# Decoder layer on eight cores: two splits of one weight panel moved up, six key products moved up, and the last chunk's sums in banks of their own

## The edit

The high half of piece 2 of panel gg is made before ACT reads out the gate groups, and that of piece 3 before Abs; both came after Exp. Two of the eight k steps of key group 2 (six matmuls) come before the last row of prior tokens (t = 6) instead of after it. The down products of the last chunk go into three banks of their own, dl0 (512 columns), dl1 and dl2 (256 columns each), one after the other; dn0 and dn1 are complete one chunk earlier, and DVE adds them to x then, so that each of the three column parts gets one more addition at the end, of its own bank.

```diff
--- before.py
+++ after.py
@@ -145,6 +145,7 @@
            ("x2T1", 1), ("mq0", 2), ("mq1", 3), ("qT0", 6), ("mem6", 4), ("qT1", 7), ("sc0", 0), ("sc1", 1), ("mem7", 5),
            ("pT0", 2), ("pT1", 3), ("ov0", 6), ("ov1", 7), ("mo0", 2), ("mo1", 3), ("x3T0", 0), ("x3T1", 1)]
 GROUPS += [(f"gu{c}", 4 + c % 3) for c in range(NCH)] + [(f"hT{c}", c % 2) for c in range(NCH)] + [("dn0", 2), ("dn1", 3)]
+GROUPS += [("dl0", 7), ("dl1", 4), ("dl2", 6)]
 
 
 def bank_table():
@@ -650,6 +651,8 @@
                     key_group(0, range(0, 5) if t == 2 else range(5, KT))
                 if t in (4, 6):
                     key_group(1, range(0, 3) if t == 4 else range(3, KT))
+                if t == 6:
+                    key_group(2, range(0, 2))
                 pe.wait_ge(xt_hi, t + 1)
                 pe.wait_ge(xt_lo, t + 1)
                 wait_evacuated(pe, f"kT{t // 2}")
@@ -663,7 +666,7 @@
                         ins.then_inc(full(y), 1)
                 if t < TT - 2:
                     ins.then_inc(xn_used, 1)
-            key_group(2)
+            key_group(2, range(2, KT))
             wait_bank(pe, "S")
             for k in range(KT):
                 if k % 2 == 0:
@@ -896,18 +899,27 @@
                 wait_evacuated(pe, f"hT{c}")
                 last = c == NCH - 1
 
-                for f, n in [(f, n) for n in range(2) for f in range(2)] if last else [(f, n) for f in range(2) for n in range(2)]:
+                if last:
+                    for i, (_, first, end) in enumerate(OUT_PARTS):
+                        wait_bank(pe, f"dl{i}")
+                        for f in range(2):
+                            p = piece_of(f"dn{c}", f)
+                            split_ready(p)
+                            ins = three(bank(f"dl{i}")[:, 0:end - first], hidhi[c % 2][:, f, :], hidlo[c % 2][:, f, :],
+                                        w_hi_of(p)[:, first:end], w_lo_of(p)[:, first:end], f == 0, f == 1)
+                        ins.then_inc(full(f"dl{i}"), 1)
+                    return
+                for f in range(2):
                     p = piece_of(f"dn{c}", f)
                     split_ready(p)
-                    if c == 0 and f == 0:
-                        wait_bank(pe, f"dn{n}")
-                    cc = slice(n * HALF, (n + 1) * HALF)
-                    ins = three(bank(f"dn{n}"), hidhi[c % 2][:, f, :], hidlo[c % 2][:, f, :], w_hi_of(p)[:, cc], w_lo_of(p)[:, cc],
-                                c == 0 and f == 0, last and f == 1)
-                    if last and f == 1:
-                        ins.then_inc(full(f"dn{n}"), 1)
-                    if not last and n == 1:
-                        ins.then_inc(w_used, 1)
+                    for n in range(2):
+                        if c == 0 and f == 0:
+                            wait_bank(pe, f"dn{n}")
+                        cc = slice(n * HALF, (n + 1) * HALF)
+                        ins = three(bank(f"dn{n}"), hidhi[c % 2][:, f, :], hidlo[c % 2][:, f, :], w_hi_of(p)[:, cc], w_lo_of(p)[:, cc],
+                                    c == 0 and f == 0, c == NCH - 2 and f == 1)
+                        if n == 1:
+                            ins.then_inc(w_used, 1)
 
 
             token_out("gu0", "x3", "b", range(0, 4))
@@ -978,6 +990,7 @@
             for hf in range(2):
                 wait_full(act, f"lrT{hf}")
                 act.activation(lrt[:, hf * HALF:(hf + 1) * HALF], bank(f"lrT{hf}")[0:3 * RANK, :], ACT.Copy).then_inc(freed(f"lrT{hf}"), 1)
+            high("gg", 2, 1)
             for f in range(2):
                 for hf in range(2):
                     g = f"gate{f}{hf}"
@@ -989,13 +1002,13 @@
             act.activation(rrow[:], bank("rT")[0:TT, 0:P], ACT.Copy).then_inc(freed("rT"), 1)
             wait_evacuated(act, "rT")
             act.dma_start(rstd_row, rrow[:]).then_inc(row_written, 16)
+            high("gg", 3)
             for f in range(2):
                 for hf in range(2):
                     wait_evacuated(act, f"gate{f}{hf}")
             st.mark(act.activation(gt[:], pre[:], ACT.Abs))
             st.settle()
             st.mark(act.activation(gt[:], gt[:], ACT.Exp, scale=-1.0))
-            high("gg", 2)
             st.settle()
             act.activation(gt[:], gt[:], ACT.Ln, bias=1.0).then_inc(log_ready, 1)
             act.wait_ge(row_written, 16)
@@ -1628,10 +1641,14 @@
                     low(f"dn{n}")
                 if c + 2 < NCH:
                     low(f"gu{c + 2}")
-            for n, a, b in OUT_PARTS:
-                wait_full(dve, f"dn{n}")
-                dve.tensor_tensor(xres[:, a:b], xres[:, a:b], bank(f"dn{n}")[:, a - n * HALF:b - n * HALF],
-                                  ALU.add).then_inc(out_ready, 1)
+            dve.wait_ge(w_used, USED_COUNT[piece_of(f"dn{NCH - 2}", 1)])
+            for n in range(2):
+                a = n * HALF
+                st.mark(dve.tensor_tensor(xres[:, a:a + HALF], xres[:, a:a + HALF], bank(f"dn{n}"), ALU.add))
+            st.settle()
+            for i, (_, a, b) in enumerate(OUT_PARTS):
+                wait_full(dve, f"dl{i}")
+                dve.tensor_tensor(xres[:, a:b], xres[:, a:b], bank(f"dl{i}")[:, 0:b - a], ALU.add).then_inc(out_ready, 1)
 
 
 def lay_out(inputs):
```

## The computation

```python
h = rms_norm(x, mix_norm_w)
x = x + parallel_mixer(h, ...)            # gated linear attention (4 heads) and stick-breaking attention (8 heads)
h = rms_norm(x, xattn_norm_w)
x = x + memory_cross_attention(h, ...)    # 256 memory tokens, 4 heads
h = rms_norm(x, ffn_norm_w)
x = x + (silu(gate) * up) @ w_down        # gate, up = split(h @ w_gate_up), hidden width 2816

# gated linear attention: per-step log forget gate from 16 ranks
gk = log_sigmoid(gk_lr @ w_gk_up + b_gk) / 16
```

## The kernel as it stood

| | us |
|---|---|
| time, median of 3 runs | 393.62 (393.23 to 394.1) |
| time of the profiled execution | 393.48 |
| its span on the slowest core (core 3) | 391.7 |
| PE busy | 383.4 (98%) |
| DVE busy | 265.9 (68%) |
| ACT busy | 254.7 (65%) |
| share of PE in the chain that ended last | 94% |
| PE's waits for ACT, DVE and POOL, in the list of waits | 1.3 + 1.8 + 1.1 |
| PE's waits that the list puts down to "issue" | 0.9 |

### Its profile

How to read it: one execution, slowest core, us unless ns; L and a number is a source line. 1 busy time by engine, 2 the same in 40 slices (tenths; PEclk the granted TensorE clock), 3 DMA queues, 4 the chain that set the end, 5 groups by cost and what they waited for, 6 DMA issues and landing times.

```text
span 391.7 us, 5694 instructions; the slowest of 8 cores (389.0 to 391.7 us)
## 1 busy us (share of the span) xinstructions
PE 383.4 (98%) x2081; PEld 318.4 (81%) x2081; DVE 265.9 (68%) x331; ACT 254.7 (65%) x403; POOL 2.4 (1%) x15
## 2 busy tenths in 40 slices
PE   7999998999999999999999999999999999999996
PEld 7998876888989797887676777888887888888885
DVE  1675218853832356636999964986489999999863
ACT  4657777677722215045787899797587997776761
POOL 2000000000000000000000000000000000000000
PEclk9999999999999999999999999999999999999999
DMA  7997928566743222049943314999999999999901
GB/s 186 301 334 248 314 82 204 173 214 174 237 124 83 83 71 91 2 183 256 323 152 109 107 55 136 307 351 337 331 323 327 336 341 341 306 333 338 339 13 54
DMA packets 24442, 84.39 MB, mean 215 GB/s; under 512 B 2856, under 2 KB 4192, under 8 KB 24288
## 3 DMA queue, kind: packets, MB, share of 16 engines
q1 hardware_dynamic: 24256, 83.51, 66.1%
q10 hardware_dynamic: 160, 0.53, 0.8%
HBM read 83.50 MB, written 0.53 MB: 215 GB/s over the span
## 4 chain that ended last, share of the span: by engine, by line
PE 94%; ACT 2%; DMA 1%; issue 1%; DVE 1%; SPq 0%; ACTq 0%; DVEq 0%
PE ps_all L488 26%; PE ps_all L490 25%; PE ps_all L489 25%; PE ps_all L535 7%; PE ps_all L523 4%; PE ps_all L742 2%; PE ps_all L769 2%; DMA kgraw<-w_kg 1%; PE ps_all L871 1%; ACT pre L985 1%; PE ps_all L692 1%; ACT gt L995 0%; ACT gt L997 0%; ACT whi L938 0%; DVE wlo L1291 0%
## 5 line engine op out<-in xcount | busy, mean ns | idle before, releaser
L1291 DVE TENSOR_TENSOR wlo<-raw,whi 128x1024 fp32r<-128x1024 f32 x128 | 149.6, 1216 | 34.1 <-ACT whi L938 33.8
L938 ACT ACTIVATE whi<-raw 128x1024 fp32r<-128x1024 f32 x124 | 122.3, 1056 | 3.1 <-DMA raw<-weights 3.0
L488 PE MATMUL ps_all<-whi,hTb_hi 128*128 128x512 f32 x104 | 41.0, 394 | 0.0
L490 PE MATMUL ps_all<-wlo,hTb_hi 128*128 128x512 f32 x104 | 40.6, 391 | 0.0
L489 PE MATMUL ps_all<-whi,hTb_lo 128*128 128x512 f32 x104 | 40.5, 389 | 0.0
L488 PE MATMUL ps_all<-whi,xhi 128*128 128x512 f32 (+1 forms) x96 | 37.0, 385 | 1.8 <-DVE wlo L1291 1.8
L490 PE MATMUL ps_all<-wlo,xhi 128*128 128x512 f32 (+1 forms) x96 | 36.5, 381 | 0.0
L489 PE MATMUL ps_all<-whi,xlo 128*128 128x512 f32 (+1 forms) x96 | 36.5, 381 | 0.0
L488 PE MATMUL ps_all<-whi,mhi 128*128 128x512 f32 x64 | 27.2, 425 | 0.0
L488 PE MATMUL ps_all<-xhi,whi 128*128 128x512 f32 x64 | 25.5, 399 | 0.0
L490 PE MATMUL ps_all<-wlo,mhi 128*128 128x512 f32 x64 | 25.1, 392 | 0.0
(11 more groups left out here) (221 smaller groups left out, 742.4 us busy)
## 6 DMA issues: line engine op xcount, KB each, us to landing
raw<-weights SPq DMA_DIRECT2D x128, 512.0 KB, 12.3
xn<-x_n SPq DMA_DIRECT2D x15, 512.0 KB, 5.0
xraw<-x_t SPq DMA_DIRECT2D x7, 512.0 KB, 9.8
kgraw<-w_kg SPq DMA_DIRECT2D x8, 136.0 KB, 9.5
xn<-mem_n SPq DMA_DIRECT2D x2, 512.0 KB, 8.5
mraw<-mem_t SPq DMA_DIRECT2D x1, 1024.0 KB, 6.1
xraw<-x_t SPq DMA_DIRECT2D x2, 256.0 KB, 4.2
rb<-rstd_row ACTq DMA_DIRECT2D x1, 512.0 KB, 8.9
```

The costliest lines, as they stand in the source:

```text
L488: pe.matmul(dst, s_hi, m_hi, start=first, stop=False, skip_group_check=True)
L490: return pe.matmul(dst, s_hi, m_lo, start=False, stop=last, skip_group_check=True)
L938: act.activation(w_hi_of(p)[:], raw[RAW_SLOT[p][0]][:], ACT.Identity).then_inc(hi_made["act"], 1)
L1291: dve.tensor_tensor(w_lo_of(p)[:], raw[RAW_SLOT[p][0]][:], w_hi_of(p)[:].bitcast(F32), ALU.subtract).then_inc(lo_made["dve"], 1)
```

## On the chip

New time over old: 0.9932, so faster.

| | before | with the change |
|---|---|---|
| time, median | 393.76 us (8 runs, 392.54 to 395.5) | 391.24 us (5 runs, 390.02 to 392.32) |
| time of the profiled execution | 393.48 us | 391.77 us |
| its spans, by core | 389.0 to 391.7 us, mean 390.8 | 386.7 to 390.0 us, mean 388.1 |

The ratio of the times is 0.9932, with a 95% interval from 0.9907 to 0.9958: faster by 0.7%, some 2.7 us. Three more executions with the change took 403.4 to 404.3 us, in which two cores ran at a mean granted clock of 0.947; they are left out above, as in the ratio.

What follows compares the result with a forecast made beforehand. PE was taken to bound the kernel, busy for 98% of the span; gains of 1.6 + 0.9 + 0.3 = 2.8 us took 393.6 to 390.8 us. Predicted was 390.9 us, range 390.0 to 392.4 us.

Steps and rivals of the forecast that it cites:

- the freed bank: Behind gg: the next value group needs the bank ACT frees at 62.85 us, after Ln; 0.2 us taken for this.
- the second term: Before the last row of prior tokens: six matmuls, 1.37 us, fill PE's 0.89 us wait; 0.9 us gained, nothing new opens.
- the wait inside gg: In gg, PE's 1.78 us wait for the low half of piece 2 goes; 1.6 us gained after the bank's cost.
- The end: After the last matmul: one DVE addition instead of two (0.75 us together), narrow parts costing under 0.1 us; 0.3 us counted.
- Nothing was given back later: Rest of the kernel: it follows PE, since loads are released by PE; the whole 2.8 us stays gained.
- The strongest way to the other side: Freed time waited out at vs4 bank, tiles' loads, later y split; added waits, last chunk's order cost more: 394.5 us; slower 0.04.

## Afterwards

### Why the prediction was right, and where its terms were off

Forecast was 390.9 us (390.0 to 392.4) and faster, by three gains of 1.6, 0.9 and 0.3 us, of which the first already bore 0.2 us for a bank. Measured was a ratio of 0.9932, 2.7 us less, and a median of 391.24 us. The sum and the order of its terms were right. Within them the cost of the freed bank and the wait itself were both too small, and that these two cancelled was luck; the second term was read on one core and was too large for most.

**The main cause is the wait inside gg.** Before, TensorE stood still in the middle of panel gg, for 1.78 us by the profile of core 3, because ScalarE made the high half of piece 2 only after Abs and Exp of the gates. With the two splits moved up and nothing else, the kernel took 392.16 us, a ratio of 0.9954, and the stretch from the turned ranks to the turned decays fell from 26.22 to 24.56 us in the median. The forecast said 1.6 us for this; it was 1.66.

**The step that failed in it is that the freed bank costs 0.2 us.** The argument was that value group 4, behind gg, needs the bank from which ScalarE reads value group 2 after Ln, that this happens at 62.85 us, and that Ln moves up by 0.9 us; the 0.2 us was then taken and not worked out. 62.85 us is where that read-out starts on core 3; it lasts 0.66 us, so the bank was free at 63.51 us, 0.9 us before group 4 began (64.42 us). With the splits moved up and nothing else, Ln did move up by 0.94 us on a core without a late load, as forecast; but TensorE came to the bank 2.05 us earlier and not 1.8. Those three numbers leave 2.05 - 0.94 - 0.9, some 0.2 us; measured were 0.39 us, as the first matmul of group 4 came 0.28 us late and the next one another 0.11 us.

It cost more wherever loads came late, and the forecast had no term for that. ScalarE splits pieces 0 and 1 of gg ahead of the ranks, as before, and piece 2 now ahead of the gates, so each of these loads that lands late delays the gates, Ln and the bank. With the whole change, core 2 had to wait 0.85 us for the load of piece 2 before the gates could be read out, and lost 1.1 us at the bank; core 0, where the splits of the first two pieces and of piece 2 all waited for loads, lost 1.34 us, of which 1.07 us are listed as idle. On core 3 it was 0.66 us: the split of piece 1 waited for its load, the ranks were read out behind it, the gates' read-out began 3.30 us after the first transpose of the ranks instead of 3.01, and Ln moved up only from 11.93 to 11.26 us after it. The cleanest cores lost 0.35 to 0.40 us. With this bank read out before Abs, the same stretch was 24.14 us on seven of eight cores and the loss was gone.

The term came out right nevertheless, by luck, because the wait was taken too small by as much. The profile says 1.78 us idle, but from start to start the gap was 61.60 - 59.44 = 2.16 us where the pace is 0.23, and the next matmul came 0.31 us later instead of 0.23: 2.0 us in all. The idle time is counted from the modelled end of a matmul, 0.39 us after its start, so it tells about 0.2 us less than the wait cost. The stretches agree: 26.19 us on core 3 before, less 24.14 us with the bank freed early, is 2.05 us, and less the 0.39 us at the bank it is 1.66.

**The key products worked as told, but 0.9 us was the size of one core.** Six matmuls ahead of the last row of prior tokens filled the wait for its tile, and the 18 left after the row still hid the splits of y: from the start of the row to the first product of S it took 6.98 us instead of 8.41, with no wait at either end. But the gap ahead of that row (last matmul to first, from start to start) was 1.28 us on the core that was read and 0.22, 0.22, 0.22, 0.40, 0.55, 1.09 and 2.08 us on the others, of which 0.23 us is the pace: 1.05 us lost on that core, 0.53 in the mean. The stretch with all the rows fell by 0.65 us in the mean. Alone, this part gave a ratio of 0.9975 (0.9953 to 0.9998), 1.0 us with an interval almost as wide as that. With this part alone, one core still waited, 0.76 us listed, because its tile came later than the six matmuls could cover. What a load that lands late costs has to be read on every core.

**The end was as told.** One addition of 256 columns less behind the last matmul, and matmuls of 256 columns 0.12 us apart: with this part alone, the stretch from the last transposes to the end was 8.62 instead of 9.06 us in the mean, where 0.3 us was forecast. In the time alone it doesn't stand out (0.9986, 0.9965 to 1.0008).

**Nothing was given back later, as told.** From the first product of S to the last transposes of the hidden values it took 242.3 us before, after and in each experiment, though the loads ran at 302 to 351 GB/s from about 245 to 370 us: the kernel issues them as TensorE releases the buffers, and none came late to it.

The strongest way to the other side was a time of 394.5 us, from waits that come back at the bank, at the tiles' loads and at the y splits. Of the three only the bank's came: 0.35 to 1.34 us on seven of the eight cores, out of a wait that had cost 2.0 us.

Each alone, the three parts gave 0.46, 0.25 and 0.14%, together 0.85%, and the whole is 0.68% with an interval from 0.42 to 0.93. The intervals are too wide to say whether they take anything from one another.

### What to carry to other kernels

On an engine that is busy for 98% of the time, what can be gained without taking work from it is its few waits of a microsecond and what follows its last instruction. A split of a weight can be put where the splitting engine waits for this one; it then needs its load there, and where that load is late it holds up all that stands behind it (0.85 us on one core here). When such a wait is taken away, look at once at the next thing that the slow engine releases, here a bank: it becomes the next wait, and moving its read-out as well brought the stretch from 25.06 to 24.14 us in the median. Measure a wait from start to start against the pace, and on all cores, since the time is that of the slowest.

### What was not expected of the hardware

On a few cores a wait was followed by a loss nearly as large as its own: TensorE's clock fell to half. On core 4 of the kernel before, PE stood still in gg for as long as on core 3. Its granted clock in stretches before, in and after the wait (the third number from the end of each line):

```profile
56.00:58.00 2.00, 2.00 (x10) 1.65 (x10) 0.00 (x0) 1.97 (x3) 0.00 (x0) 1.00 0.00 0
58.00:60.00 2.00, 0.49 (x3) 0.07 (x1) 1.05 (x1) 2.00 (x3) 0.00 (x0) 1.00 0.84 281
60.00:61.00 1.00, 0.68 (x3) 0.62 (x4) 1.00 (x2) 1.00 (x1) 0.00 (x0) 1.00 0.70 287
61.10:64.20 3.10, 3.10 (x9) 2.40 (x8) 2.65 (x5) 3.10 (x5) 0.00 (x0) 0.50 0.67 246
64.50:67.00 2.50, 2.50 (x12) 2.06 (x11) 2.50 (x2) 0.20 (x1) 0.00 (x0) 1.00 0.96 175
```

```profile
60.32 0.47 PE L488 MATMUL ps_all<-whi,xhi 128*128 128x512 f32 x1 [1.83 <-DVE wlo L1291]
...
61.97 0.63 PE L490 MATMUL ps_all<-wlo,xhi 128*128 128x512 f32 x1
62.40 0.63 PE L488 MATMUL ps_all<-whi,xhi 128*128 128x512 f32 x1
...
64.50 0.40 PE L490 MATMUL ps_all<-wlo,xhi 128*128 128x512 f32 x1
64.74 0.40 PE L488 MATMUL ps_all<-whi,xhi 128*128 128x512 f32 x1
```

After 1.83 us of standing still, the clock was 0.50 (1.2 GHz) from 61.1 to 64.2 us and 1.00 (2.4 GHz) again from 64.5; the matmuls came 0.43 us apart instead of 0.23. Eight of them cost 1.6 us, and the stretch from the turned ranks to the turned decays took 27.83 us instead of 26.2. Core 3 had the same wait, 1.78 us, and kept its clock at 1.00. With the change, core 4 waited 1.39 us for the turned ranks, since the loads of the first pieces of gg came late and their splits stood before the ranks in ScalarE's order. That order is not of the change: core 5 of the kernel before waited 1.70 us in the same place, and kept its clock. On core 4 the clock was 0.50 from 54.2 to 57.2 us, and it became the slowest core.

The profiled executions of the six kernels have eight such stretches on 48 cores. Three began within 1.4 us after the wait in gg, on 3 of the 24 cores that had it (1.70 to 1.83 us on all of them); one is that of core 4 with the change; four began between 7.4 and 8.9 us, after a wait of 1.80 to 2.46 us for the first split weights. None was without such a wait ahead of it, and most of the waits had none behind them. What decides between the two is not shown.

The Trainium skill, in "TensorE: Matmul & The Clock Gate", Part 1: The HAM clock gate, says that this gate lets TensorE's clock through in full or by half, set by how busy the engine has recently been, and that matmuls of 512 columns start 426.7 ns apart at the half; by the starts above, 0.43 us, the trace agrees.

Such a stretch often goes with the slowest core. In 22 executions of the kernel before, 26 of 176 cores had a mean granted clock below 0.9975; their median span was 392.5 us against 390.0 us of the others. 17 executions had such a core, and in 15 of them it was the slowest. Not all of the 2.5 us need be the low clock: the four stretches at 7.4 to 8.9 us stand behind the longest waits in that place, as no other of the 48 cores waited over 1.78 us there. With the change it was 4 cores of 40. Whether taking the wait in gg away makes them rarer stays open: it was 48 of 336 cores in 42 executions of kernels with that wait, and 13 of 136 in 17 executions of kernels without it, 14% and 10%.
